# Three token chunks of a weight tile interleaved over two sets of PSUM banks in a dense decoder step

**Profiler page.** How to read it: one execution, slowest core, us unless ns; L and a number is a source line. 1 busy time by engine, 2 the same in 40 slices (tenths; PEclk the granted TensorE clock), 3 DMA queues, 4 the chain that set the end, 5 groups by cost and what they waited for, 6 DMA issues and landing times.

```text
span 3153.1 us, 53325 instructions
## 1 busy us (share of the span) xinstructions
PE 2951.1 (94%) x20056; PEld 2776.8 (88%) x20056; DVE 1595.5 (51%) x2285; ACT 969.8 (31%) x1946; POOL 1264.5 (40%) x1028
## 2 busy tenths in 40 slices
PE   6999987899999999987999999997989999999996
PEld 6999986899999999986787777785879999999995
DVE  3565665752322312365777777777682232321336
ACT  2324331121001101124777777777131100100102
POOL 4222221233333333323676667675313333333330
PEclk8999997999999999998999999998999999999998
DMA  3111110234344343322444444444001111111111
GB/s 99 41 42 35 41 40 22 80 101 153 127 140 140 128 146 126 120 73 72 137 131 134 134 132 123 124 139 116 28 27 52 47 47 40 46 47 47 47 40 55
DMA packets 380993, 269.43 MB, mean 85 GB/s; under 512 B 12452, under 2 KB 376689, under 8 KB 378804
## 3 DMA queue, kind: packets, MB, share of 16 engines
q1 hardware_dynamic: 371764, 263.03, 27.7%
q10 hardware_dynamic: 9088, 4.52, 0.5%
HBM read 243.71 MB, written 82.51 MB: 103 GB/s over the span
## 4 chain that ended last, share of the span: by engine, by line
PE 82%; DVE 7%; ACT 4%; issue 2%; POOL 2%; DMA 1%; SPq 1%; DVEq 0%; ACTq 0%; POOLq 0%
PE bank L1681 62%; PE bank L1830 6%; PE bank L1904 2%; PE bank L1845 2%; PE bank L1924 2%; POOL E L756 1%; PE bank L1704 1%; PE bank L1894 1%; DVE E L1448 1%; ACT L L994 1%; ACT E L984 1%; DVE L L1458 1%; PE bank L1937 1%; PE bank L1882 1%; DMA PK<-k_by_sample 1%
## 5 line engine op out<-in xcount | busy, mean ns | idle before, releaser
L688 POOL TENSOR_TENSOR WH<-RAW,zero 128x1024 fp32r<-128x1024 f32 (+1 forms) x170 | 317.6, 1868 | 1482.0 <-PE bank L1681 1480.8
L1681 PE MATMUL bank<-XH,WH 128*128 128x352 f32 x2688 | 879.7, 327 | 18.5 <-DVE XL L1581 7.1
L1681 PE MATMUL bank<-XH,WL 128*128 128x352 f32 x2688 | 867.3, 323 | 0.0
L1681 PE MATMUL bank<-XL,WH 128*128 128x352 f32 x2688 | 867.2, 323 | 0.0
L1681 PEld LDWEIGHTS bank<-XH,WH 128*128 128x128 f32 x2688 | 509.1, 189 | 23.7 <-issue 19.4
L1681 PEld LDWEIGHTS bank<-XH,WL 128*128 128x128 f32 x2688 | 510.3, 190 | 0.5
L1681 PEld LDWEIGHTS bank<-XL,WH 128*128 128x128 f32 x2688 | 508.4, 189 | 0.0
L1681 PE MATMUL bank<-HH,WH 128*128 128x352 f32 x1440 | 468.4, 325 | 26.6 <-DVE HL L1406 17.0
L1681 PE MATMUL bank<-HH,WL 128*128 128x352 f32 x1440 | 465.7, 323 | 0.0
L1681 PE MATMUL bank<-HL,WH 128*128 128x352 f32 x1440 | 465.5, 323 | 0.0
L1620 DVE TENSOR_TENSOR HF<-SG,bank 128x352 f32<-128x352 f32 x132 | 68.6, 521 | 721.4 <-PE bank L1681 713.4
(11 more groups left out here) (275 smaller groups left out, 4266.3 us busy)
## 6 DMA issues: line engine op xcount, KB each, us to landing
k_by_sample<-in_cache_k_dram SPq DMA_DIRECT2D x64, 512.0 KB, 4.8
v_by_sample<-in_cache_v_dram SPq DMA_DIRECT2D x64, 512.0 KB, 5.7
PK<-k_by_sample SPq DMA_DIRECT2D x128, 256.0 KB, 3.2
PV<-v_by_sample SPq DMA_DIRECT2D x128, 256.0 KB, 4.6
RAW<-in_ffn_w_gate_dram SPq DMA_DIRECT2D x44, 512.0 KB, 3.8
RAW<-in_ffn_w_up_dram SPq DMA_DIRECT2D x44, 512.0 KB, 3.8
RAW<-in_ffn_w_down_dram SPq DMA_DIRECT2D x32, 512.0 KB, 4.0
RAW<-in_ab_w_in_dram SPq DMA_DIRECT2D x24, 512.0 KB, 3.8
```

What stands on the lines that cost most here:

```text
L688: nc.gpsimd.tensor_tensor(WH[slot][:, 0:kb, :], RAW[slot][:, 0:kb, :], zero[:].to_broadcast([P, kb, P]), ALU.add).then_inc(w_split, 1)
L1681: last = t.matmul(to[:, 0:CW], w[slot][:, k, :], x[:, k, CH[c]], start=n == 0, stop=n == 3 * kb - 1)
```

**Timings so far.**

| | before |
|---|---|
| runs | 3160.32, 3154.93, 3155.73 us |
| median | 3155.73 us |
| span of the profiled execution (its own time is not listed apart from the runs) | 3153.1 us |
| TensorE matmuls busy | 2951.1 us (94%), 20056 matmuls |
| TensorE weight loads busy | 2776.8 us (88%), 20056 loads |
| VectorE busy | 1595.5 us (51%) |
| GpSimd busy | 1264.5 us (40%) |
| ScalarE busy | 969.8 us (31%) |
| share of L1681 (the matmul of `product`) in the chain that ended last | 61.7% |

**Task.**

```python
def swiglu(h, wg, wu, wd):                       # D_MODEL 1024, FFN_HIDDEN 2816
    return (jax.nn.silu(h @ wg) * (h @ wu)) @ wd

# layer 0: mixer_ab(h) = concat([a_out, o]) @ w_out      layer 1: mixer_c(h) = attention(h) @ w_out
hp = layer_norm(DN_ALPHA * hp + mp, ln1_g[layer], ln1_b[layer])
hp = layer_norm(DN_ALPHA * hp + swiglu(hp, ffn_w_gate[layer], ffn_w_up[layer], ffn_w_down[layer]), ln2_g[layer], ln2_b[layer])
# the same two lines for hs, the sample tokens
```

**Patch.** In the loops of `out_stage` and of gate and up tiles, one call of `whole_tile` replaces three calls of `product`. It goes through the blocks, within a block through the three terms, and within a term through the three chunks, each in a bank of its own; even tiles take banks 0 to 2, odd tiles 3 to 5. TensorE's waits are now made once ahead of the tile, for all three chunks, except the wait for the last hidden block of a down tile. VectorE reads the banks accordingly. The count of matmuls and weight loads that the program issues, their shapes and their operands stay. The products at the stage ends (`TAIL`) and the first pair of gate and up tiles of a layer still go by `product`.

```diff
-                            unit(2 * j + s, c, u, banks[c], u + 1)
+                            unit(2 * j + s, c, u, banks[3 * s + c], u + 1)
...
-                        gated(j, lambda c: start + 6 * j + 3 + c, 0)
+                        gated(j, lambda c: start + 6 * j + 3 + c, 3)
...
+            def whole_tile(slot, kb, xh, xl, first_bank, last_waits=None):
+
+                for k in range(kb):
+                    for i, (w, x) in enumerate(((WH, xh), (WL, xh), (WH, xl))):
+                        for c in range(3):
+                            if last_waits is not None and k == kb - 1 and i == 0:
+                                pe.wait_ge(*last_waits[c])
+                            last = t.matmul(banks[first_bank + c][:, 0:CW], w[slot][:, k, :], x[:, k, CH[c]],
+                                            start=k == 0 and i == 0, stop=k == kb - 1 and i == 2)
+                            if k == kb - 1 and i == 2:
+                                last.then_inc(d_mm, 1)
...
-                        for c in range(3):
-                            if c == 0:
-                                pe.wait_ge(w_split, 2 * TB[stage] + 4 * j + 2 * s + 5)
-                            if mixed is not None:
-                                pe.wait_ge(m_lo, 3 * mixed + c + 1)
-                            pe.wait_ge(res1, units[stage] + 6 * j + 3 * s + c + 1)
-                            products(s, c)
+                        pe.wait_ge(w_split, 2 * TB[stage] + 4 * j + 2 * s + 5)
+                        if mixed is not None:
+                            pe.wait_ge(m_lo, 3 * mixed + 3)
+                        late = None
+                        if gated is not None:
+                            pe.wait_ge(up_read, 3 * gated + 3)
+                            pe.wait_ge(h_lo, 3 * gated)
+                            late = [(h_lo, 3 * gated + c + 1) for c in range(3)]
+                        pe.wait_ge(res1, units[stage] + 6 * j + 3 * s)
+                        whole_tile(s, kb, HH, HL, 3 * s, late)
...
-                    pe.wait_ge(res1, before + (1 if (s, c) == (1, 2) else 0))
-                    products(s, c, TAIL_BANK[c] if s else c)
+                    pe.wait_ge(res1, before + (1 if (s, c) == (1, 2) else -3 if (s, c) == (0, 0) else 0))
+                    product(s, kb, c, HH, HL, TAIL_BANK[c] if s else c)
...
-                            for c in range(3):
-                                if c == 0:
-                                    pe.wait_ge(w_split, 2 * TB[stage] + 4 * j + 2 * s + 5)
-                                if s == 0:
-                                    pe.wait_ge(up_read, 3 * done + 3 * j + c + 1)
-                                else:
-                                    pe.wait_ge(gate_read, 3 * done + 3 * j + c + 1)
-                                product(s, KD, c, XH, XL)
+                            pe.wait_ge(w_split, 2 * TB[stage] + 4 * j + 2 * s + 5)
+                            if s:
+                                pe.wait_ge(up_read, 3 * done + 3 * j + 3)
+                            else:
+                                pe.wait_ge(gate_read, 3 * done + 3 * j)
+                            whole_tile(s, KD, XH, XL, 3 * s)
```

**Forecast.** The prediction took TensorE to bound the dense loops, kept the matmul step unchanged and summed the added boundary waits to 38 us, all on TensorE's path. It forecast 3192 us, range 3165 to 3212.

**Outcome.** Change in run time: +1.9%.

The kernel became slower: 3215.69 us (median, 3211.45 to 3219.92) against 3155.33 us before (3154.51 to 3160.32), a ratio of 1.0188 with a 95% interval of 1.0176 to 1.02. That is 60.4 us more, and 3.7 us beyond the top of the predicted range. The profiled execution took 3215.52 us.

A forecast was written before the change was run, and what follows sets the result against it.

The forecast's parts named there:

- So I keep 159.6 ns.: Dense loops: each matmul inside them keeps its 159.6 ns step, neither shorter nor longer under the new order.
- boundary terms: Waits added at stage boundaries, where TensorE waits for all three chunks ending together: 38 us in sum.
- The output projections: Ahead of both output projections: wait for three HL pieces instead of one, two thirds of 9.10 us, twice, 12 us.
- Six turns from up to down: From up to down tiles: each waits for three multiplies of 0.52 us, about 1.7 us, 10 us in all.
- Two turns from the first down loop to the next gate tile: Wait through three residual units there, some 5 us instead of 1 each, 8 us for both.
- its 1.56 us row: Residual operation L1524 at turns from down to gate: stretched to 1.56 us or more between the 0.52 us reads.
- The two later turns: Later turns from a down loop to the next gate tile: add 2 us together.
- The tails: Entry to four tails, a 2.60 us sum between the reads: about 6 us net of a wait falling away.
- The forecast's rival: Dense loops: bank change removes 12.9 ns from 9,864 matmuls, 127 us, ending near 3067 us; faster by over 0.2%: chance 0.15.

**Why the prediction failed although its mechanism held.**

**The main cause.** In the changed kernel the three chunks of a tile start together and end together, so that at every turn from one loop to the next TensorE stands still until VectorE is through all three. With only the boundary tiles put back to chunk by chunk, each chunk with its own waits, the kernel took 3167.78 us: 47.9 us of the 60.4 us that the change had cost. The prediction named this mechanism and its places: it said that the change leaves all matmuls in the program and adds waits at stage boundaries, 38 us in sum (which makes 3194 us on 3155.73; the forecast says 3192).

**The step that failed: "So I keep 159.6 ns."** The forecast gave the matmuls inside the loops a change of zero, from a row in attention in which a matmul of 512 columns with the weights of the one before it still took 0.24 us. That row bears on whether repeated weights help, and they do not: interleaved, the down loops stepped at 160 ns as before. It says nothing on whether another order of operands can hurt. The gate and up loops, whose operands XH and XL start at multiples of 128 bytes, went from 159.1 ns (912.15 to 1095.39 us, 1,152 matmuls) to 161.9 ns. On 6,048 matmuls that is about 17 us; without it the time would have been near 3199 us, inside the range, and the boundary terms, 46 us instead of 38, would not have led out of it. Two runs show what it is: with XH and XL 32 bytes further and the order of work untouched the kernel took 3203.59 us and these loops stepped at 160.1 ns; with the same move of tiles but without the 32 bytes it took 3216.33 us and they stepped at 161.9 ns. The average of 159.6 ns over a stretch of up and down tiles also hid that the up tiles were the faster ones before.

**The boundary terms, one by one.**

- The output projections were to wait for three HL pieces, 12 us. Measured: 23.0 us instead of 17.0 and 12.4 instead of 6.4, 12.0 us. Right.
- Six turns from up to down, 10 us. Measured: from the last up start to the first down start 1.62 us instead of 0.16 us, 8.8 us in all. Right in kind, a little large.
- Two turns from the first down loop to the next gate tile, 8 us. Measured: 5.7 us idle instead of 1.0, 9.4 us. Right in kind, a little small: the second residual operation was stretched to 1.86 and 2.03 us by GpSimd's split of the next weights, as the forecast took from its 1.56 us row.
- The two later turns, 2 us. Measured: 3.1 us idle for both instead of 2.0, 1.1 us.
- The tails, 6 us net. Measured: out of the intervals from the first matmul of a stage to the first gate matmul and to the last tail matmul, 4.7 and 4.4 us at the two output projections and 0.9 us at each third down loop, 10.9 us. The idle time itself was near the sum: 3.4 us instead of 0.8 at each of the first two entries and 1.7 instead of 0.8 at the others, 7 us. The rest is the clock: behind both of the first two entries it was 0.50 (606.20 to 609.40 us, and 2336.70 to 2340.00 us in the other layer), where before it was 1.00, and the output projections started with 4.5 and 3.6 us at 0.50 instead of 3.1 and 2.9. The longer idle time ahead of them is not shown to be the cause of that: with the boundary tiles chunk by chunk it was 16.9 us, as before, and the first start at 0.50 still lasted 4.5 us.
- Not in the sum at all: after the 5.7 us stall at the turn from down to gate the granted clock was 0.50, from 933.8 to 940.6 us, where it had stayed at 1.00 after the 1.0 us stall before. The loop behind it took 188.91 us for 1,152 matmuls, and 188.20 us in the other layer, where 161.9 ns each make 186.5 us: about 4 us for both.

These terms add up to 46 us, the step to 17 us; the measured difference is 60.4 us, and the rest, -2.6 us, lies outside the changed stages, where two profiles of unchanged code differ by a few us: 3.7 us more ahead of the first HL piece (it starts at 513.45 us before and at 517.18 us after), 4.1 us less from the first layer's last tail matmul to the other output projection (without its HL wait), 2.0 us less behind the last matmul of the last down loop.

**The other side.** The forecast's rival, that changing the bank for each matmul removes the 12.9 ns above 352 columns at 2.4 GHz, gave 3067 us. It is refuted: with banks changing at every matmul no gate, up or down loop stepped below 160.0 ns. With the chunks again one after another inside a tile, and the two bank sets and the merged waits kept, the kernel took 3171.3 us and the gate and up loops were back at 1072 matmuls in 170 us, so there the second bank set neither cost nor gained.

**What to carry to other kernels.**

Finishing one piece of a tile early is worth something wherever the next stage waits on it: at a turn between loops, work that ends piece by piece lets the other engines hide behind the remaining pieces, while interleaved pieces all end last, and every read after them stands on the path. Where interleaving is wanted inside a loop, keep its first and last tile piece by piece; here that gave back 47.9 us of 60.4. And take a matmul's step from rows of the same loop with the same operands, not from the mean of a longer stretch: a new order of operands can change it by nearly 2% (159.1 to 161.9 ns here) with no wait to show for it.

**What the runs showed of the hardware that was not expected.**

- The step of a 352-column fp32r matmul at full clock depends on where its moving operand starts in SBUF and on the order of the starts. With chunks 1408 bytes apart and blocks 4224 bytes apart, at multiples of 128 bytes, chunk by chunk gave 159.1 ns and the interleaved order 161.9 ns; at 32 bytes past them both orders gave 160.1 ns. Which property of the start decides was not tried.
- Loading the same weights for three matmuls in a row did not shorten the step anywhere: 502 matmuls fit into 80 us of the down loop in either order. The Trainium skill's page "TensorE: Matmul & The Clock Gate", section "Wait — 56ns, not 53.3ns?", gives a warm step of columns over 2.4 GHz plus about 2.5 ns, which would be 149 ns here as an estimate from that page; the fastest loop of these runs stepped at 159.1 ns, so for this operand type the measurement decides.
- A stall of 5.7 us was followed by 4.89 us of matmuls at a granted clock of 0.50, and one of 3.4 us by some 3.4 us at 0.50; idle times of 1.0 to 1.7 us between and in the FFN loops left it at 1.00. The Trainium skill's page "TensorE: Matmul & The Clock Gate", section "What's actually happening", says that the throttled clock is the default state and that activity releases it, which agrees with these rows.
